# Chunk inverses of an RWKV-7 layer: 32x32 quadrant products become 64x64 block-diagonal products

**Trace summary.** The page is one execution under the profiler, slowest core; times in us unless marked ns, Lnnn a source line. Parts: engine busy times, 40 slices in busy tenths (PEclk is TensorE's granted clock), DMA queues, the critical chain, the costliest instruction groups (busy, mean ns, idle before and its releaser), DMA issues. The chain is left out here.

```text
span 1802.6 us, 46425 instructions
## 1 busy us (share of the span) xinstructions
PE 1656.9 (92%) x20338; PEld 1535.0 (85%) x20338; DVE 868.6 (48%) x1190; ACT 647.6 (36%) x1086; POOL 612.6 (34%) x322
## 2 busy tenths in 40 slices
PE   6988999999999987999978898988799999999995
PEld 6965999999999976888867676675699999999994
DVE  2146576666643237623254444443276666644324
ACT  3266243233221224333455555543233233322123
POOL 3334334444443331223333222220243444444330
PEclk9998999999999997999979999999699999999998
DMA  6610232222232323222201000000322222223321
GB/s 199 180 30 1 76 120 82 81 82 81 82 88 87 90 63 89 102 60 71 57 3 28 16 16 16 16 11 10 103 83 80 81 82 81 81 79 93 93 64 52
DMA packets 238312, 126.61 MB, mean 70 GB/s; under 512 B 51323, under 2 KB 235180, under 8 KB 238004
## 3 DMA queue, kind: packets, MB, share of 16 engines
q1 hardware_dynamic: 233138, 114.71, 22.2%
q10 hardware_dynamic: 5026, 9.70, 1.5%
HBM read 116.86 MB, written 12.64 MB: 72 GB/s over the span
## 5 line engine op out<-in xcount | busy, mean ns | idle before, releaser
L584 POOL TENSOR_TENSOR wl<-raw,wh 128x1024 fp32r<-128x1024 f32 (+1 forms) x172 | 479.1, 2786 | 779.8 <-ACT wh L1467 779.8
L748 PE MATMUL ps<-xh_all,wh 128*128 128x290 f32 (+1 forms) x2112 | 462.9, 301 | 29.2 <-DVE xl_all L2177 14.3
L748 PE MATMUL ps<-xh_all,wl 128*128 128x290 f32 (+1 forms) x2112 | 457.9, 298 | 0.0
L748 PE MATMUL ps<-xl_all,wh 128*128 128x290 f32 (+1 forms) x2112 | 456.8, 298 | 0.0
L1467 ACT CAST wh<-raw 128x1024 fp32r<-128x1024 f32 (+1 forms) x172 | 191.0, 1112 | 598.8 <-PE ps L748 590.9
L748 PEld LDWEIGHTS ps<-xh_all,wh 128*128 128x128 f32 x2112 | 344.7, 191 | 40.8 <-issue 15.8
L748 PEld LDWEIGHTS ps<-xl_all,wh 128*128 128x128 f32 x2112 | 343.7, 191 | 0.0
L748 PEld LDWEIGHTS ps<-xh_all,wl 128*128 128x128 f32 x2112 | 343.2, 191 | 0.0
L748 PE MATMUL ps<-hh,wh 128*128 128x288 f32 x704 | 148.0, 292 | 0.0
L748 PE MATMUL ps<-hl,wh 128*128 128x288 f32 x704 | 148.0, 292 | 0.0
L748 PE MATMUL ps<-hh,wl 128*128 128x288 f32 x704 | 148.0, 292 | 0.0
(11 more groups left out here) (373 smaller groups left out, 2291.1 us busy)
## 6 DMA issues: line engine op xcount, KB each, us to landing
raw<-in_ffn_w_gu SPq DMA_DIRECT2D x88, 512.0 KB, 3.7
raw<-in_ffn_w_down SPq DMA_DIRECT2D x32, 704.0 KB, 4.4
raw<-in_rwkv_w_rkv SPq DMA_DIRECT2D x24, 512.0 KB, 3.9
raw<-in_attn_w_qkv SPq DMA_DIRECT2D x24, 256.0 KB, 3.6
raw<-in_attn_w_o SPq DMA_DIRECT2D x32, 128.0 KB, 2.8
raw<-in_rwkv_w_o SPq DMA_DIRECT2D x8, 512.0 KB, 3.9
spread<-table ACTq DMA_DIRECT2D x1, 3072.0 KB, 14.6
x_kept<-x SPq DMA_DIRECT2D x1, 2304.0 KB, 9.7
```

Source lines behind the costliest of these rows:

```text
L584: nc.gpsimd.tensor_tensor(wl[:, s, 0:ph.kb, :], raw[:, s, 0:ph.kb, :], wh[:, s, 0:ph.kb, :].bitcast(F32), ALU.subtract).then_inc(raw_free, 1)
L748: out = mm(ps[:, 2 * a + b, 0:n], w[:, s, k, :], o[:, k, b, 0:n] if wide else o[:, k0 + k, t0:t0 + TH], start=(first and k == 0 and w is w ...
```

**Timings so far.**

- three runs: 1800.26, 1803.13, 1803.66 us; median 1803.13 us
- profiled execution: 1804.44 us, its span 1802.6 us
- TensorE busy over the span: 1656.9 us (92%)
- ScalarE, VectorE, GpSimd busy: 647.6, 868.6, 612.6 us
- granted TensorE clock, whole run: 0.952 of full
- stretch of 40 us from 1080 to 1120 us, in the slots: TensorE busy 35.85, ScalarE 18.80, VectorE 17.63, GpSimd 8.80 us; clock 0.91
- stretch of 40 us from 1160 to 1200 us, in the slots: TensorE busy 35.66, ScalarE 20.93, VectorE 18.27, GpSimd 10.85 us; clock 0.96

**Reference program.**

```python
def step(S, inp):
    r_t, d_t, k_t, v_t, kk_t, a_t = inp
    sa = jnp.einsum('bhvk,bhk->bhv', S, -kk_t)
    S = (S * d_t[:, :, None, :] + sa[..., None] * (kk_t * a_t)[:, :, None, :]
         + v_t[..., None] * k_t[:, :, None, :])
    return S, jnp.einsum('bhvk,bhk->bhv', S, r_t)

S, o = lax.scan(step, s0.astype(jnp.float32), seq)
```

**Patch.**

`level_y` and `level_x` issue one matmul for both diagonal blocks of a head: the stationary operand is a 64x64 block-diagonal matrix, so 16 matmuls of 64x64 by 64x32 stand in for 32 of 32x32 by 32x32. For this, the masks in `lm` are 64 columns wide per chunk, zero outside the block (GpSimd writes 128x512 instead of 128x256), and `lm` holds two levels instead of four, so that the mask of level 3 and 4 waits until an earlier one has been read and is made after `sample_masks`. ScalarE writes `yb` twice, from the same PSUM columns, each time scaled by 1 or 0 per partition, so that it is block-diagonal. `a21` and `yb2` share one tile; `l0` is gone, its product is made in `xt` in place; `uc_s` and `sac_s` lie elsewhere; `lnr` is one row, and the other row is `lnw[:, 4]`.

```diff
-            def level_masks(i):
+            def level_masks(i, levels):
                 pool.wait_ge(ev("ld"), i + 1)
-                lv = const("levels").rearrange("p (l n) -> p l n", l=LEVELS)
-                for level in range(1, levels_of(i)):
-                    nc.gpsimd.tensor_tensor(blocks(lm[:, level - 1, :]), blocks(ld[:]), spread(lv[:, level, :], 1, [P, NCH, HB]), ALU.mult
-                                            ).then_inc(ev("lm"), 1)
+                lv = const("levels").rearrange("p (l z n) -> p l z n", l=LEVELS - 1, z=2)
+                for level in levels:
+                    if level >= levels_of(i):
+                        continue
+                    if level >= 3:
+                        pool.wait_ge(ev("y"), steps_before(i) + level - 2)
+                    nc.gpsimd.tensor_tensor(lm[:, level % 2], spread(blocks(ld[:]), 2, [P, NCH, 2, HB]),
+                                            spread(lv[:, level - 1], 1, [P, NCH, 2, HB]), ALU.mult).then_inc(ev("lm"), 1)
...
                 if A2:
-                    level_masks(s - 1)
+                    level_masks(s - 1, (1, 2))
                 if SB:
                     sample_masks(s - 2)
+                if A2:
+                    level_masks(s - 1, (3, 4))
...
                 pe.wait_ge(ev("lm"), steps_before(i) + level)
                 pe.wait_ge(ev("xt"), inverses_before(i) + level)
                 for c in range(NCH):
-                    for h in range(2):
-                        for side in range(2):
-                            qd = quad(h, side)
-                            out = mm(ps[qd, IV, hb(c)], lm[qd, level - 1, hb(c)], xs[qd, hb(c)], start=True, stop=True)
+                    for part in heads2:
+                        out = mm(ps[part, IV, hb(c)], lm[part, level % 2, c].rearrange("p z n -> p (z n)"), xs[part, hb(c)],
+                                 start=True, stop=True)
                 out.then_inc(ev("y"), 1)
...
                 for c in range(NCH):
-                    for h in range(2):
-                        for side in range(2):
-                            qd = quad(h, side)
-                            out = mm(ps[qd, IV, hb(NCH + c)], yb[qd, hb(c)], xt[qd, hb(c)], start=True, stop=True)
+                    for part in heads2:
+                        out = mm(ps[part, IV, hb(NCH + c)], yb[part, c].rearrange("p z n -> p (z n)"), xt[part, hb(c)],
+                                 start=True, stop=True)
                 out.then_inc(ev("xm"), 1)
...
                 act.wait_ge(ev("y"), steps_before(i) + level)
-                A(yb[:], ps[:, IV, 0:DG], ACT.Copy).then_inc(ev("yb"), 1)
+                for side in range(2):
+                    out = A(yb[:, :, side, :], blocks(ps[:, IV, 0:DG]), ACT.Copy, scale=const("sides")[:, side:side + 1])
+                out.then_inc(ev("yb"), 1)
...
-                link(V.tensor_tensor(blocks(l0[:]), blocks(ld[:]), first, ALU.mult))
                 if i:
                     dve.wait_ge(ev("tt"), i)
-                link(V.tensor_tensor(blocks(xt[:]), blocks(l0[:]), const("eye32").unsqueeze(1).to_broadcast([P, NCH, HB]), ALU.add))
+                link(V.tensor_tensor(blocks(xt[:]), blocks(ld[:]), first, ALU.mult))
+                link(V.tensor_tensor(blocks(xt[:]), blocks(xt[:]), const("eye32").unsqueeze(1).to_broadcast([P, NCH, HB]), ALU.add))
                 V.transpose(xs[:], xt[:]).then_inc(ev("xt"), 1)
```

More of the change, by code:

```diff
@@ L73, in constant_layout @@
     sizes = [("ident", P), ("ident2", HD), ("bdones", P), ("centre", P), ("mean", P), ("strict_p", HD), ("incl_p", HD),
-             ("strict_s", HD), ("incl_s", HD), ("eye32", HB), ("diag_p", HB), ("diag_s", HB), ("levels", LEVELS * HB),
+             ("strict_s", HD), ("incl_s", HD), ("eye32", HB), ("diag_p", HB), ("diag_s", HB), ("first", HB), ("levels", (LEVELS - 1) * HD), ("sides", 2),
              ("seqmask", DB), ("eps", 2)]
@@ L121, in constants @@
         lv[:, level] = (r // (2 * b) == b32 // (2 * b)) & ((r // b) % 2 == 0) & ((b32 // b) % 2 == 1)
-    put("levels", lv)
+    side = (s // HB) == np.arange(2)[None, :]
+    put("first", lv[:, 0])
+    put("levels", lv[:, 1:, None, :] * side[:, None, :, None])
+    put("sides", side)
     put("seqmask", (s // DT) == np.arange(DB)[None, :])
@@ L182, in build_program @@
                  ("lnw", [P, 5, T], F32)]
-        (nat, s0t, pci, bm, km, sout, outs_s, bt, tok, ld, l0, lm, xs, xt, yb, a21, yb2, tt_s, gr, tt, zr, oS, g2h, g2l, g2m,
-         tok_s, uc, sac) = region(
+        (nat, s0t, pci, bm, km, sout, outs_s, bt, tok, ld, lm, xs, xt, yb, corners, tt_s, gr, tt, zr, oS, g2h, g2l, g2m,
+         tok_s, uc, sac, uc_s, sac_s) = region(
             ("nat", [P, 2, DB, HD], F32), ("s0t", [P, DB, HD], F32), ("pci", [P, DB, HD], F32),
             ("bm", [P, DB, HD], F32), ("km", [P, DB, HD], F32), ("sout", [P, 2, DB, HD], F32), ("outs_s", [P, SEQ], F32),
-            ("bt", [P, 2, SEQ], F32), ("tok", [P, 2, 3, SEQ], F32), ("ld", [P, DG], F32), ("l0", [P, DG], F32),
-            ("lm", [P, LEVELS - 1, DG], F32), ("xs", [P, DG], F32), ("xt", [P, DG], F32), ("yb", [P, DG], F32),
-            ("a21", [P, DG], F32), ("yb2", [P, DG], F32), ("tt_s", [P, NCH, CH], F32),
+            ("bt", [P, 2, SEQ], F32), ("tok", [P, 2, 3, SEQ], F32), ("ld", [P, DG], F32),
+            ("lm", [P, 2, NCH, 2, HB], F32), ("xs", [P, DG], F32), ("xt", [P, DG], F32), ("yb", [P, NCH, 2, HB], F32),
+            ("corners", [P, DG], F32), ("tt_s", [P, NCH, CH], F32),
             ("gr", [P, 2, 3, SEQ], F32), ("tt", [P, 2, NCH, CH], F32), ("zr", [P, 3, NCH, 2, CH], F32), ("oS", [P, 2, SEQ], F32),
             ("g2h", [P, D], F32R), ("g2l", [P, D], F32R), ("g2m", [3 * G_REST, D], F32R), ("tok_s", [P, 3, SEQ], F32), ("uc", [P, 2, HD], F32),
-            ("sac", [P, 2, HD], F32))
+            ("sac", [P, 2, HD], F32), ("uc_s", [P, HD], F32), ("sac_s", [P, HD], F32))
         x, raw, wh, wl, xh_all, xl_all, lnw = [ctx.enter_context(nc.sbuf_tensor(n, s, d)) for n, s, d in dense]
@@ L210, in build_program @@
             ("stat", [P, NS_BUF, 3, GROUP], F32))
-        hh, hl, lnr, gate_sc, up_sc = region(("hh", [P, FB, T], F32R), ("hl", [P, FB, T], F32R), ("lnr", [P, 2, T], F32),
+        hh, hl, lnr, gate_sc, up_sc = region(("hh", [P, FB, T], F32R), ("hl", [P, FB, T], F32R), ("lnr", [P, T], F32),
                                              ("gate_sc", [P, 2, 2], F32), ("up_sc", [P, 2], F32))
@@ L223, in build_program @@
         sg = mf
-        cc, cc_s, e0, e2, sga, sq, ga, rsd, S_c, uc_s, ut_s, sac_s, spc, pc, pc_s, pw, zr_s, gr_s = region(
+        cc, cc_s, e0, e2, sga, sq, ga, rsd, S_c, ut_s, spc, pc, pc_s, pw, zr_s, gr_s = region(
             ("cc", [P, PADP], F32), ("cc_s", [P, PADS], F32), ("e0", [P, PADS], F32), ("e2", [P, SEQ], F32), ("sga", [P, SEQ], F32),
-            ("sq", [P, SEQ], F32), ("ga", [P, SEQ], F32), ("rsd", [P, SEQ], F32), ("S_c", [P, NCH, HD], F32), ("uc_s", [P, HD], F32), ("ut_s", [P, 2, NS], F32), ("sac_s", [P, HD], F32), ("spc", [P, HD], F32),
+            ("sq", [P, SEQ], F32), ("ga", [P, SEQ], F32), ("rsd", [P, SEQ], F32), ("S_c", [P, NCH, HD], F32), ("ut_s", [P, 2, NS], F32), ("spc", [P, HD], F32),
             ("pc", [P, 3, NCH], F32), ("pc_s", [P, NPAIR, DB], F32), ("pw", [P, NPAIR, HD], F32), ("zr_s", [P, NPAIR, 2, CH], F32),
@@ L1123, in merge_y @@
                     for h in range(2):
-                        out = mm(ps[quad(h, 1), IV, hb(c)], a21[quad(h, 0), hb(c)], xs[quad(h, 0), hb(c)], start=True, stop=True)
+                        out = mm(ps[quad(h, 1), IV, hb(c)], corners[quad(h, 0), hb(c)], xs[quad(h, 0), hb(c)], start=True, stop=True)
                 out.then_inc(ev("y2"), 1)
@@ L1131, in merge_t @@
                     for h in range(2):
-                        out = mm(ps[quad(h, 0), IV, hb(NCH + c)], yb2[quad(h, 1), hb(c)], xt[quad(h, 1), hb(c)], start=True, stop=True)
+                        out = mm(ps[quad(h, 0), IV, hb(NCH + c)], corners[quad(h, 1), hb(c)], xt[quad(h, 1), hb(c)], start=True, stop=True)
                 out.then_inc(ev("t12"), 1)
@@ L1570, in deviation @@
                     act.wait_ge(ev("act_log"), logs[0])
-                    A(lnr[:, 0, :], lnw[:, 1, :], ACT.Exp, scale=-0.5).then_inc(ev("ln_rsd"), 1)
+                    A(lnw[:, 4, :], lnw[:, 1, :], ACT.Exp, scale=-0.5).then_inc(ev("ln_rsd"), 1)
                 def normed(j):
@@ L1839, in corner @@
                 for h in range(2):
-                    out = A(a21[quad(h, 0), :], ps[quad(h, 0), IV, DG:2 * DG], ACT.Copy)
+                    out = A(corners[quad(h, 0), :], ps[quad(h, 0), IV, DG:2 * DG], ACT.Copy)
                 out.then_inc(ev("a21"), 1)
@@ L1856, in merge_y @@
                 for h in range(2):
-                    out = A(yb2[quad(h, 1), :], ps[quad(h, 1), IV, 0:DG], ACT.Copy)
+                    out = A(corners[quad(h, 1), :], ps[quad(h, 1), IV, 0:DG], ACT.Copy)
                 out.then_inc(ev("yb2"), 1)
@@ L2181, in ffn @@
```

(8 more changed lines are left out.)

**Forecast.** The prediction took TensorE, busy about 36 of every 40 us in the slots, to set the pace. Its terms, 18 + 4 - 11 + 3 - 5 = +9 us, gave 1812 us, range 1794 to 1826.

**Outcome.** Change in run time: -0.34%.

The changed kernel takes 1793.64 us (median of 20 runs, 1785.27 to 1801.24) against 1801.05 us before (20 runs, 1791.24 to 1807.22): a ratio of 0.9966, 95% interval 0.9951 to 0.9981. By that ratio it is some 6 us faster, by the medians 7.4 us. A second chip gave 1793.61 against 1798.83 us, 0.9967 (0.9949 to 0.9984). The forecast was 1812 us, slower.

What follows compares the result with a forecast made beforehand.

Steps and rivals of the forecast that it cites:

- what a group of products costs: In the 68 level-product groups: about 0.95 us against 0.68, so 0.27 us more each, 18 us in all.
- Half clock: In eight full slots, at least one group each falls into a half-clock stretch; its extra beyond 0.27 adds about 4 us.
- Stops for issue: In the middle of the level groups, nearly all of TensorE's 11.8 us of standing still comes back, -11 us.
- ScalarE: small: ScalarE's copy doubles, 13 us in all, mostly hidden behind TensorE products; about 3 us come through at the decay exponentials.
- Waits filled: Some of TensorE's extra time fills waits that it already has, -5 us, an estimate.
- The strongest rival: Issue gaps in level groups cause half clock; without them some 2 us per slot go, about 1795 us; chance faster 0.28.

**Why the prediction was wrong.**

**The cause of the outcome.** The kernel became about 6 us faster because TensorE no longer stands still for issue in the middle of its level products. Before, that took 11.8 us in 15 stops; after, nothing. With the 64x64 products alone turned back into 32x32 ones, all else of the change kept, 11.4 and 13.1 us of stops were there again in two traces, and the time was 1804.56 us against 1793.61 us for the changed kernel on one chip (the kernel before: 1798.83 us); on another it was 1798.04 us, as long as the kernel before there, 1798.08 us. Against this stand 68 groups that each take 0.12 us more, 8 us. The other waits of TensorE for issue in that variant went too: with them they took 15.6 and 15.7 us. 8 less 15.6 is about -8 us, where the products alone are worth about 7 us at equal clock; the rest of the change gives back some 2 us.

The stops are waits for instructions. The kept traces list every packet of the instruction queue: in the kernel before and in both traces of the variant each of the 45 stops in level products ends 1.2 to 1.5 us after such a packet does, while the packets follow each other in the slots by 3.3 to 7.1 us, about 4 us in the median. The changed kernel has 4352 records of matmuls and weight loads fewer and 17 packets fewer, so 256 of these records go with a packet. As 32x32 products 256 records run off in 1.4 us (twice 0.68), as 64x64 ones in 3.6 us (four times 0.91): only the second is slower than the 3.3 us at which packets follow each other at the closest.

**The step that failed: what a group of products costs.** The forecast put 0.27 us more on each of 68 groups, 18 us, from the lengths of the groups themselves. Two rows of 16 products with a 64x64 stationary operand, 0.93 and 1.04 us, were to enclose the new group, put at 0.95, and it measures 0.91 us against 0.68: the length was nearly right. What was missed lies beside the group. The row of a group doesn't hold the time lost around it: a 32x32 group starts 0.22 us after the 64x64 step ahead of it, a 64x64 group 0.12 us after. With that 0.10 us saved, the price from the step ahead to the step behind is 0.12 us at full clock, some 8 us in all instead of 18, an estimate that takes all 68 groups alike. One of the two rows had the loss in it: the 1.04 us stood right behind a 32x32 group, and the same products behind a 64x64 group take 0.92 us in the changed kernel (chain of waits, start us, length us):

```profile
1052.69 0.91 PE ps L1113 x32
1053.60 0.92 PE ps L1244 x32
```

The Trainium skill, "TensorEngine Tiling (Array Packing)", section "Key Properties", says that a change of the tiling mode, not merely of the tile, drains TensorE; the trace agrees, since the 0.10 us go exactly where the form no longer changes and stay, at 0.21 to 0.22 us from the step ahead, at the merge products that are still 32x32.

**Half clock: a term too many.** The forecast added 4 us since in each of eight slots one group would fall into a stretch at 1.2 GHz and cost 0.5 us more there. Such stretches remained in two of the five full slots in each trace of the changed kernel; a slot with one takes 42.0 us against 40.6. From the step ahead to the step behind, the last group of a full slot with such a stretch takes 1.1 to 1.7 us in the two traces of the changed kernel and 1.2 to 1.4 us before, so no extra beyond the 0.12 us is to be seen. Nor does the mean clock of many runs differ.

**Stops for issue: right, and too small.** 11 us were expected back; all 11.8 came, and the smaller stops at other steps on top, 2.5 us before. That they come where small products run off fastest is borne out: with as many 32x32 products as before in an order that takes 1.04 us a group, the stops fell to 2.6 us, while the kernel slowed to 1816.55 us, with 0.36 us more for each group.

**ScalarE: small, as said.** The copies cost more than double (2 x 471 ns against 383 ns), but most of it is hidden. What comes through shows in TensorE's waits for ScalarE's copy in the state chain: 7.8 us instead of 5.3, and 7.4 and 7.7 us in the variant that keeps the doubled copies but has 32x32 products. All parts of the change but TensorE's together cost about 2 us against the forecast 3. (ScalarE was busy some 19 to 21 of 40 us in the slots, a little over half of TensorE's 36, where the forecast had every other engine at half or less; no term hangs on it.)

**Waits filled: not seen.** The forecast let 5 us of TensorE's extra time vanish in waits that it had. Its three waits for the state chain grew instead of shrinking, from 16.1 to 20.9 us; ScalarE's copy, counted above, has 2.5 us of that.

**The strongest rival: right in its time, 1795 us, wrong in its reason.** It had the stops bring the clock down, so that without them the half-clock stretches go. The first pair of traces looked just like that: 215.9 us for five full slots before and 206.0 us after, with 2.4 GHz granted throughout in three slots after and in none before. But the variant with 32x32 products and its stops ran three of five full slots at full clock in one trace and two in another, and over 36 and 32 runs the granted clock is 0.9594 before and 0.9593 after, known to about 0.001, or 1 us. The gain is there at equal clock, 5.5 us. Stops are able to bring the clock down: with two stops of about 1 us put into each slot of the changed kernel, it fell to 0.941 to 0.944 in every run and the time rose to 1836.87 us, 43 us for 16 us of stops. Why those of the kernel before, of 0.2 to 1.6 us, did not lower it on average stays open.

**What to carry to other kernels.**

Price a group of small matmuls by the distance between the steps on either side of it, not by its own length: the change into another tile form and stops in the middle belong to it. A burst of very short instructions can run off faster than TensorE is fed, here 256 records in 1.4 us against a packet each 3.3 us at best; products twice as wide, half of them multiplying zeros, can then be cheaper. Before a difference of two traces is put down to the clock, compare the granted clock over many runs: here it lay between 0.952 and 0.966 from run to run of the two kernels, at about 1 us per 0.001, more than the change was worth.

**What the runs showed of the hardware.**

- TensorE stood still for issue 11 to 13 us when 64 records of 32x32 products ran off in 0.68 us, 2.6 us at 1.04 us for the same 64, and not at all at 0.91 us for 32 records. Each of the 45 stops of the first kind, in three traces, ends 1.2 to 1.5 us after a packet of the instruction queue does; the packets are of 16 KB, and follow each other in the slots by 3.3 us at the closest. The Trainium skill, "Runtime: NRT & Kernel Launch", section "Instruction fetch mechanics", has instructions refilled in blocks of 16 KiB, 256 instructions, which fits these packets, and says that the fetch stays hidden since instructions are issued more slowly than it fills. Here it is not hidden: 15 stops of 0.2 to 1.6 us in the kernel before.
- A group of 32x32 products between 64x64 ones cost 0.10 us on top of its own length, around the change of form.
- 16 products with a 64x64 stationary operand, behind other 64x64 products, took about as long with 16 moving columns (0.92 us), 32 (0.91) and 64 (0.93).
- Two stops of about 1 us in each slot of the changed kernel brought the mean granted clock from 0.959 down to between 0.941 and 0.944.
